# Opening of a split-precision feed-forward layer regrouped into eight chunk steps with transposed tokens and packed early weights

### What is the reference?

```python
mod = jax.nn.silu(c) @ w_ada[l] + b_ada[l]                 # c: 1024, w_ada: 1024 x 9216
sh1, sc1, g1, ... = jnp.split(mod[:, None, :], 9, axis=-1)
u = x * (1.0 + sc1) + sh1                                  # 1024 x 1024
x = layer_norm(ALPHA * x + 0.5 * (1.0 + g1) * swiglu(u, ffn1_wg[l], ffn1_wu[l], ffn1_wd[l]), ...)
# swiglu: (silu(u @ wg) * (u @ wu)) @ wd, wg and wu: 1024 x 2816
```

### Which lines change?

The host now hands in x transposed and cut into 128-feature chunks, the early weights packed by chunk, the bias and norm columns ready made, and wg and wu packed so that a partition's row of a block lies in one piece. The opening has eight steps, one per 128-feature chunk, in the order q = 0 to 3, each with feature half d = 0 and 1. In a step ScalarE and VectorE weigh eight 128x256 pieces, two one-column matmuls sum them, VectorE adds the bias, ScalarE scales and rounds two 128x512 pieces, VectorE takes the rests, and TensorE adds that chunk to all eight plain results (24 matmuls). All eight PSUM banks are open at once; bank 7 lends two columns to the sums, and those two columns of its product are made up in seven small products at the last step. The 64 transposes are gone. Block 1's weights land in a place of their own (the blend temporaries) and are split by GpSimd; GpSimd also makes s1, s2, s3 and s4, which VectorE made before.

```diff
-PLAIN = ("b11", "b12", "b21", "b22")
-SLOT = {(0, "b11"): "t1", (0, "b12"): "b11", (0, "b21"): "b21", (0, "b22"): "t4",
-        (1, "b11"): "t2", (1, "b12"): "t3", (1, "b21"): "b22", (1, "b22"): "t1"}
-OPEN_HALVES = ((0, 0), (1, 0), (0, 1), (1, 1))
+PLAIN = ("b11", "b21", "b12", "b22")
+SLOT = {(0, "b11"): "b11", (0, "b12"): "t2", (0, "b21"): "b21", (0, "b22"): "t4",
+        (1, "b11"): "t3", (1, "b12"): "t1", (1, "b21"): "b22", (1, "b22"): "extra"}
+HALF_OF = {"b11": ("g", 0), "b12": ("u", 0), "b21": ("g", 1), "b22": ("u", 1)}
...
+EARLY_STEPS = tuple((q, d) for q in range(KC) for d in range(2))
+EARLY_CUTS = 2
+EARLY_RING = 4
+CLEARED = EARLY + 1
+SUM_BANK, SUM_AT = 7, HALF - EARLY
+class ByChunks:
+    steps = EARLY_STEPS
+    pieces = tuple((f, what, n) for n in range(len(EARLY_STEPS)) for f in range(2) for what in PLACE)
+    homes = ("a11", "s4", "s3", "a12", "a22", "s1", "s2")
+    def __init__(self):
+        open_0 = [(0, what, n) for n in (0, 1) for what in PLACE]
+        open_1 = [(1, what, n) for n in (0, 1) for what in PLACE]
+        self.opening = open_0 + open_1 + list(self.pieces[4 * len(PLACE):])
...
+    def load_second(self, sp, k):
+        at = 2 * "gu".index(k)
+        sp.dma_start(self.temps[:, at:at + 2, :].rearrange("p d n -> p (d n)"),
+                     self.src[1, :, "gu".index(k), :, :].rearrange("p c n -> p (c n)")).then_inc(self.second_in[k], 16)
...
-    def turn(self, pe, x, uf, m):
-        at, k = divmod(m, KC)
-        t, d = divmod(self.plan.quarters[at], 2)
-        if self.plan.placed_by(m):
-            pe.wait_ge(self.placed, self.plan.placed_by(m))
-        for i in range(4):
-            last = pe.transpose(self.banks[:, self.plan.bank(m), i * P:(i + 1) * P],
-                                x[:, 4 * t + i, (d * KC + k) * P:(d * KC + k + 1) * P], self.ident[:, :])
-        last.then_inc(self.turned, 1)
-    def place(self, act, uf, m, scale, shift):
-        at, k = divmod(m, KC)
-        blk = self.plan.quarters[at]
-        c = blk % 2 * KC + k
-        act.wait_ge(self.turned, m + 1)
-        act.activation(uf[:, blk, k, :], self.banks[:, self.plan.bank(m), :], ACT.Identity, scale=scale[:, c:c + 1],
-                       bias=shift[:, c:c + 1]).then_inc(self.placed, 1)
...
+    def place(self, act, uf, n, t, scale, shift):
+        q, d = self.plan.steps[n]
+        c, u = d * KC + q, uf[:, n, t, :]
+        act.activation(u, u, ACT.Identity, scale=scale[:, c:c + 1], bias=shift[:, c:c + 1]).then_inc(self.placed, 1)
...
-    def make_s1(self, dve, uf, k):
-        dve.wait_ge(self.placed, self.quarter_placed(3, k))
-        dve.wait_ge(self.s_made["s3"], k + 1)
-        dve.wait_ge(self.a_split["a21"], k + 1)
-        dve.tensor_tensor(uf[:, 2, k, :], uf[:, 2, k, :], uf[:, 3, k, :], ALU.add).then_inc(self.s_made["s1"], 1)
...
+        pool.wait_ge(self.placed, self.quarter_placed("a22", k))
+        pool.wait_ge(self.s_made["s3"], k + 1)
+        pool.wait_ge(self.a_split["a21"], k + 1)
+        pool.tensor_tensor(self.blend_place(uf, "s1", k), self.blend_place(uf, "a21", k), self.blend_place(uf, "a22", k),
+                           ALU.add).then_inc(self.s_made["s1"], 1)
...
+    def plain_product(self, pe, f, what, n, cols=slice(0, HALF), first=True):
+        (q, d), t = self.plan.steps[n], int(what[1])
         w = {"g": ("b11", "b21"), "u": ("b12", "b22")}[what[0]][d]
         bank, a, slot = 4 * f + PLACE[what], f"a{t + 1}{d + 1}", SLOT[f, w]
-        pe.wait_ge(self.split if f else self.first_split, PLAIN.index(w) + 1)
-        if d == 0 and bank in self.plan.free:
-            pe.wait_ge(self.placed, self.plan.free[bank])
-        out = self.banks[:, bank, :]
-        for c in range(KC):
-            pe.wait_ge(self.a_split[a], c + 1)
-            cols = slice(c * P, (c + 1) * P)
-            for m, (b, u) in enumerate(((self.b_hi, self.a_hi), (self.b_hi, self.a_lo), (self.b_lo, self.a_hi))):
-                last = pe.matmul(out, b[slot][:, cols], u[a][:, c, :], start=(d == 0 and c == 0 and m == 0),
-                                 stop=(d == 1 and c == KC - 1 and m == 2), skip_group_check=True)
-        last.then_inc(self.made, 1)
-    def open_products(self, pe, first, last):
-        for f, what, d in self.plan.opening[first:last]:
-            self.plain_product(pe, f, what, d)
+        pe.wait_ge((self.first_split, self.second_split)[f], PLAIN.index(w) + 1)
+        pe.wait_ge(self.a_split[a], q + 1)
+        out, rows = self.banks[:, bank, cols], slice(q * P, (q + 1) * P)
+        for m, (b, u) in enumerate(((self.b_hi, self.a_hi), (self.b_hi, self.a_lo), (self.b_lo, self.a_hi))):
+            last = pe.matmul(out, b[slot][:, rows], u[a][:, q, cols], start=(first and n == 0 and m == 0),
+                             stop=(n == len(self.plan.steps) - 1 and m == 2), skip_group_check=True)
+        return last
+    def open_products(self, pe, f, n, modulated, sums):
+        last_step = len(self.plan.steps) - 1
+        if f and n == last_step:
+            pe.wait_ge(modulated, CLEARED * sums)
+            for m in range(last_step):
+                self.plain_product(pe, f, "u1", m, slice(SUM_AT, HALF), False)
+        for what in PLACE:
+            shared = 4 * f + PLACE[what] == SUM_BANK
+            if shared and n < last_step:
+                pe.wait_ge(modulated, CLEARED * sums)
+            cols = slice(0, SUM_AT if shared and n < last_step else HALF)
+            self.plain_product(pe, f, what, n, cols).then_inc(self.made, 1)
...
+        def weights(n):
+            per = DC // EARLY_CUTS
+            for cut in range(EARLY_CUTS):
+                if n >= EARLY_RING:
+                    sp.wait_ge(w_in[n % EARLY_RING][cut], 16 * (n // EARLY_RING))
+                at = slice(cut * per, (cut + 1) * per)
+                sp.dma_start(early_w[n][:, at, :], w_early[n, :, at, :]).then_inc(w_in[n % EARLY_RING][cut], 16)
+        def tokens(n):
+            if n >= EARLY_RING:
+                sp.wait_ge(x_in[n % EARLY_RING], 16 * (n // EARLY_RING))
+            sp.dma_start(uf[:, n, :, :], x_t[n]).then_inc(x_in[n % EARLY_RING], 16)
+        weights(0)
+        sp.dma_start(cols[:, :], packed_cols).then_inc(cols_in, 16)
+        ffn.load_one(sp, 0, "g")
+        tokens(0)
+        ffn.load_one(sp, 0, "u")
+        weights(1)
+        tokens(1)
+        for k in "gu":
+            ffn.load_second(sp, k)
+        for n in range(2, len(steps)):
+            weights(n)
+            tokens(n)
+        ffn.load_next(sp, 1)
...
+        for w in PLAIN:
+            ffn.split_plain(pool, 1, w)
+        for k in range(KC - 1):
+            ffn.make_s3(pool, uf, k)
+            ffn.make_s1(pool, uf, k)
+            ffn.make_s2(pool, uf, k)
+        ffn.make_s3(pool, uf, KC - 1)
+        ffn.mix_weight(pool, 2, 0)
+        ffn.make_s1(pool, uf, KC - 1)
+        ffn.mix_weight(pool, 2, 1)
+        ffn.make_s2(pool, uf, KC - 1)
+        ffn.mix_weight(pool, 2, 2)
+        for k in range(KC):
+            ffn.make_s4(pool, uf, k)
+        ffn.mix_weight(pool, 2, 3)
...
+        def begin_early(n):
+            act.wait_ge(w_in[n % EARLY_RING][0], 16 * (n // EARLY_RING + 1))
+            act.activation(early_part[n], early_w[n][:, 0, :], ACT.Copy, scale=silu_c[:, 0:1]).then_inc(begun, 1)
+        def place_tokens(n):
+            q, d = steps[n]
+            act.wait_ge(modulated, CLEARED * n + EARLY)
+            act.wait_ge(x_in[n % EARLY_RING], 16 * (n // EARLY_RING + 1))
+            for t in range(2):
+                ffn.place(act, uf, n, t, scale, shift)
+                ffn.round_blend(act, uf, f"a{t + 1}{d + 1}", q)
+        begin_early(0)
+        for w in PLAIN[:2]:
+            ffn.round_plain(act, 0, w)
+        place_tokens(0)
+        for w in PLAIN[2:]:
+            ffn.round_plain(act, 0, w)
+        begin_early(1)
+        place_tokens(1)
         for w in PLAIN:
-            ffn.round_plain(act, 0, w)
-        for k in range(KC):
-            ffn.place(act, uf, KC + k, scale, shift)
-            ffn.round_blend(act, uf, "a21", k)
-        for w in PLAIN[:3]:
             ffn.round_plain(act, 1, w)
-        act.wait_ge(modulated, 4)
-        for k in range(KC):
-            ffn.place(act, uf, 2 * KC + k, scale, shift)
-        for k in range(KC):
-            ffn.round_blend(act, uf, "s3", k)
-        ffn.round_plain(act, 1, "b22")
-        for k in range(KC):
-            ffn.place(act, uf, 3 * KC + k, scale, shift)
-        for k in range(KC):
-            ffn.round_blend(act, uf, "a22", k)
+        for n in range(2, len(steps)):
+            begin_early(n)
+            if n % 2:
+                for name in ("s3", "s1", "s2"):
+                    ffn.round_blend(act, uf, name, n // 2 - 1)
+            place_tokens(n)
+        ffn.round_blend(act, uf, "s3", KC - 1)
+        ffn.round_weight(act, 2, "b11")
+        ffn.round_blend(act, uf, "s1", KC - 1)
         ffn.plain_silu(act, 0, 0)
-        for k in range(KC):
```

(178 more changed lines are left out.)

235 lines of the change are left out of this document (113 added, 122 removed).

### What does the profiler show before the change?

How to read it: one execution, slowest core, us unless ns; L and a number is a source line. 1 busy time by engine, 2 the same in 40 slices (tenths; PEclk the granted TensorE clock), 3 DMA queues, 4 the chain that set the end, 5 groups by cost and what they waited for, 6 DMA issues and landing times. The chain is left out here.

```text
span 1124.6 us, 17072 instructions; the slowest of 8 cores (1110.4 to 1124.6 us)
## 1 busy us (share of the span) xinstructions
PE 1058.7 (94%) x4911; PEld 869.8 (77%) x4911; DVE 797.5 (71%) x1108; ACT 506.1 (45%) x880; POOL 339.8 (30%) x292
## 2 busy tenths in 40 slices
PE   2799999999999999989899999999999999979996
PEld 2578788888888888867688787899997557868885
DVE  3776768686877777566756978564735458888897
ACT  0444323232323232233464345353466455768885
POOL 0012657565656565310122000000000222524443
PEclk9989999999999999999888999899999899988888
DMA  8913454545454546377799531065332105399970
GB/s 240 289 40 113 132 188 150 188 151 187 147 183 150 179 143 183 121 224 219 212 289 267 175 130 39 21 137 184 112 79 92 39 1 189 130 317 300 321 260 20
DMA packets 129543, 183.97 MB, mean 164 GB/s; under 512 B 14042, under 2 KB 71834, under 8 KB 129451
## 3 DMA queue, kind: packets, MB, share of 16 engines
q1 hardware_dynamic: 118220, 147.74, 42.6%
q0 software_dynamic: 11232, 35.13, 10.8%
HBM read 168.32 MB, written 12.59 MB: 161 GB/s over the span
## 5 line engine op out<-in xcount | busy, mean ns | idle before, releaser
L1259 DVE SCALAR_TENSOR_TENSOR late_part_late<-ada_rows,far_silu_c,late_part_late 128x1024 f32<-128x1024 f32 x56 | 95.8, 1711 | 45.0 <-DMA ada_rows<-in_w_ada 45.0
L550 ACT ACTIVATE ffn1A_t_hi<-ffn1A_t 128x512 fp32r<-128x512 f32 x80 | 48.4, 627 | 101.8 <-POOL ffn1A_t L542 95.3
L674 PE MATMUL ffn_banks<-ffn1S_s_hi,ffn1A_t_hi 128*128 128x512 f32 x240 | 93.8, 391 | 0.0
L674 PE MATMUL ffn_banks<-ffn1S_s_hi,ffn1A_t_lo 128*128 128x512 f32 x240 | 93.4, 389 | 0.0
L674 PE MATMUL ffn_banks<-ffn1S_s_lo,ffn1A_t_hi 128*128 128x512 f32 x240 | 93.4, 389 | 0.0
L930 PE MATMUL ffn_banks<-ffn1B_d_hi 128*128 128x512 f32 x188 | 76.9, 409 | 4.3 <-DVE ffn1B_d_lo L908 4.1
L570 DVE TENSOR_TENSOR ffn1A_t_lo<-ffn1A_t,ffn1A_t_hi 128x512 fp32r<-128x512 f32 x80 | 73.4, 937 | 9.2 <-ACT ffn1A_t_hi L550 9.2
L930 PE MATMUL ffn_banks<-ffn1B_d_lo,ffn1B_d_hi 128*128 128x512 f32 x188 | 76.2, 406 | 0.0
L930 PE MATMUL ffn_banks<-ffn1B_d_hi,ffn1B_d_lo 128*128 128x512 f32 x188 | 76.2, 405 | 0.0
L542 POOL TENSOR_TENSOR ffn1A_t<-ffn_raw_u,ffn_raw_g 128x512 f32<-128x512 f32 x20 | 28.6, 1430 | 148.6 <-DMA ffn_raw_u<-in_ffn_wu 125.8
L550 ACT ACTIVATE ffn1A_b_hi<-ffn_raw_g 128x512 fp32r<-128x512 f32 x40 | 25.1, 628 | 102.5 <-DMA ffn_raw_g<-in_ffn_wg 75.8
(11 more groups left out here) (499 smaller groups left out, 3084.7 us busy)
## 6 DMA issues: line engine op xcount, KB each, us to landing
ada_rows<-in_w_ada POOLq DMA_DIRECT2D x56, 512.0 KB, 4.7
ffn_raw_g<-in_ffn_wg SPq DMA_DIRECT2D x22, 512.0 KB, 5.6
ffn_raw_u<-in_ffn_wu SPq DMA_DIRECT2D x22, 512.0 KB, 6.7
early_w<-in_w_ada SPq DMA_DIRECT2D x16, 512.0 KB, 9.9
over_values_slot<-in_ffn_wg SPq DMA_DIRECT2D x3, 2048.0 KB, 11.2
hidden<-ffn1A_c SPq DMA_DIRECT2D x22, 256.0 KB, 6.5
hidden<-ffn1A_u SPq DMA_DIRECT2D x22, 256.0 KB, 7.3
ffn1R_pair<-hidden POOLq DMA_DIRECT2D x22, 256.0 KB, 7.5
```

The lines of the kernel that those rows point to most:

```text
L550: act.activation(self.b_hi[w][:, :], self.block_of(w), ACT.Copy).then_inc(self.rounded, 1)
L674: last = pe.matmul(out, b[w][:, cols], u[a][:, c, :], start=(not joins and c == 0 and m == 0), stop=(c == KC - 1 and m == 2), skip_group_c ...
L1259: dve.scalar_tensor_tensor(out=part_late[:, v, :], in0=ada[:, n % 2, :], scalar=silu_c[:, k:k + 1], in1=part_late[:, v, :], op0=ALU.mult, ...
```

### How fast was the old version?

| what | value |
|---|---|
| time of three runs | 1120.29 us (1118.18 to 1121.32) |
| profiled execution | 1124.6 us on the slowest core (core 3); 1110.4 to 1124.6 us over the cores |
| TensorE busy, whole span | 1058.7 us (94%) |
| TensorE busy in 20:30, 30:40, 40:50, 50:60, 60:70, 70:80 us | 7.06, 7.62, 8.40, 7.53, 8.24, 10.00 us |
| granted clock in the same stretches | 1.00, 0.83, 1.00, 0.85, 0.84, 0.97 |
| data moved in 10:20, 20:30, 30:40, 40:50, 50:60 us | 311, 283, 274, 273, 218 GB/s |
| TensorE busy in 100:200, 200:300, 300:400 us | 98.86, 99.97, 100.00 us |
| early weights, x, loads of one plain block | 16 x 512 KB, 4 x 1024 KB, 2 x 512 KB |

### Faster or slower?

Change in run time: +1.7%.

The changed kernel takes 1139.37 us against 1121.32 us for the kernel before (medians of five runs each): the ratio is 1.0166, 95% interval 1.0126 to 1.0206. The ratio leaves out the slow runs, in which the cores of a die were granted a lower clock. It is slower, where 1107 us had been forecast. Block 2 starts at 103.8 us in the median of the eight cores, not at 82 us.

What follows compares the result with a forecast made beforehand. VectorE was to set the opening's period: step 2 ends near 35 us, five periods of 8.1 us reach 76 us, last products about 6 us. Block 2 starts near 82 us, 13.6 us earlier, giving 1107 us, range 1098 to 1115 us.

Steps and rivals of the forecast that it cites:

- not at 82 us: End of the opening: block 2's first blended product was to start near 82 us, 13.6 us earlier than before.
- That VectorE and its hand-overs set the period of a step, not TensorE: Opening steps: VectorE's work and waits take 7.4 us a step; TensorE's 24 matmuls, 5.5 us, fit beneath.
- A weighing of 128x256 was put at 0.39 us by size, and seven with their hand-overs at 3.05 us: VectorE in each opening step: 0.39 us per weighing, scaled by size from a 128x1024 weighing and a 128x512 rest; seven 3.05 us.
- A step of 8.1 us with 0.7 us for GpSimd: Opening period: 7.4 us of VectorE's step plus 0.7 us because GpSimd now works inside the opening.
- sum and bias (0.9): VectorE's chain in each opening step: sum and bias cost about 0.9 us.
- waiting for ScalarE (1.4): VectorE's chain in each opening step: waiting for ScalarE's scaling and rounding costs about 1.4 us.
- two rests (2.0): VectorE's chain in each opening step: two rests with the second's wait cost 2 us.
- the three blend rests of every second step mostly fill waits: VectorE, every second opening step: three blend rests, 2.07 us, mostly fill waits.
- Step 2 done near 35 us: Opening: step 2 waits behind both blocks' weights until about 28 us and ends near 35 us.
- what follows them: After step 7, near 76 us: the last products with the repair of two columns take about 6 us.
- Nothing after block 2's start changes: Everything behind block 2's start stays the same, so the opening's gain of 13.6 us should reach the end.
- The strongest way to the other side, TensorE held at half clock: Opening: matmuls 0.42 us apart, 10.2 us a step, block 2 near 103 us, kernel about 1127 us; chance of slower 0.06.

### Why was the prediction wrong?

It named the right engine and the wrong sizes, and took what follows as untouched. The main cause of the outcome is twofold: the steps' chain on VectorE, with twice the weighing time (39.9 us in place of 19.5 us), starts block 2 8.4 us later, and that start finds VectorE 11 us behind in place of 3.5 us, after which the same products take 12.1 us more. The kernel was forecast at 1107 us and took 1139.37 us against 1121.32 us before (ratio 1.0166, interval 1.0126 to 1.0206).

- **That VectorE and its hand-overs set the period of a step, not TensorE:** right. With the small terms of the opening's products left out, a third of the matmuls, steps still took 9.9 and 11.0 us and block 2 started at 102.5 us in place of 103.8 us. With four of the seven weighings of each step left out it started at 87.3 us.
- **A weighing of 128x256 was put at 0.39 us by size, and seven with their hand-overs at 3.05 us:** this is the step that failed first. One took 0.48 us, back to back 0.57 us, so seven took 4.0 us, 5.0 us beside GpSimd and 8.8 us in step 2. The 0.39 us lies on a line through two different operations, a subtraction of 512 columns (0.69 us) and a weighing of 1024 (1.28 us). All weighings together took 39.9 us, where the larger pieces of before took 19.5 us. This doubled work, on the chain of every step, is the main cause of the longer opening: with four of the seven left out, block 2 started 16.5 us earlier and 8.1 us ahead of the kernel before.
- **A step of 8.1 us with 0.7 us for GpSimd:** steps 3 to 7 took 9.4 to 11.1 us, together 51.6 us and not 40.5 us (core 7). A short step of 9.45 us is 4.0 us of weighings (forecast 3.05), 1.4 us for sum and bias (0.9), 1.6 us of waiting for ScalarE (1.4) and 2.5 us for two rests (2.0). A long one of 11.05 us has 5.0 us of weighings beside GpSimd and 1.8 us for sum and bias. That the three blend rests of every second step mostly fill waits was right: they added about 0.1 us. With GpSimd's operations cut to two columns block 2 started 6.0 us earlier.
- **Step 2 done near 35 us:** it was 45.1 us. The forecast looked only at the transfers. On core 7 this is 10.1 us of the 22 us by which block 2 started later than forecast; the five steps are 11.1 us and what follows them 0.8 us. The sum of step 2 stands behind the products of block 1 for steps 0 and 1 in TensorE's order, which ended at 38.3 us, and GpSimd's rests of block 1 stretched step 2's weighings to 8.8 us at the same time.
- **Nothing after block 2's start changes:** wrong, and worth more than the longer opening itself: the products of blocks 2 to 21 took 396.3 us in place of 384.2 us. All four quarters now end with the last step, so on core 7 VectorE's last rest for block 2 ended 11.2 us after block 2's start (before: 3.5 us); the next block's load and the first late weights wait for that work, and TensorE waited 2 to 6 us near 120 us and in smaller pieces later. In the kernel before, ten extra subtractions on VectorE at that place, together with GpSimd's first late loads put behind one of VectorE's rests, gave products of 392.2 us, against 384.2 us in the trace of the kernel before. That such a start is enough for 8 us is shown; that its length sets the loss is not, as with GpSimd's operations of the opening cut to two columns VectorE was done after 5.3 us and the products still took 393.3 us. The rest of the 12.1 us stays open.
- **The strongest way to the other side, TensorE held at half clock:** it was often held there (matmuls 0.42 us apart, a clock of 0.66 and 0.69 in 40 to 50 and 60 to 70 us), but in steps 3 to 7 that cost the period at most 0.4 us, in the sum's hand-over. That way had block 2 start near 103 us; the measured 103.8 us agrees with it by chance, as with a third of the matmuls it was still 102.5 us.

The changed opening loses 8.4 us at its end and 12.1 us behind it; about 2 us come back in later phases, and the median span of a core in the traced executions grew by 19.2 us (medians of phases need not add up exactly).

### What carries over to other kernels?

Cutting a VectorE chain into smaller steps costs a fixed part per instruction: price a smaller operation from two sizes of the same operation, not from two different ones, with its signals, and multiply by their number. Where a dense phase follows, ask not only when it starts but how much work the other engines still owe at that moment, and which loads wait for it: starts with 11 us of such work gave up 8 to 12 us later, though one with 5 us gave up 9 us too. An engine that idles isn't free if its work slows the one that sets the period.

### What did the runs show of the hardware that was not expected?

- A late start echoes: after one wait of 2 to 6 us, TensorE's small waits of 0.3 to 3 us came back, on some cores over 300 us, although its work per block had not changed. With the late rows' loads cut to 16 columns they were gone on seven of eight cores, and TensorE was busy 100.00 us of 100.
- A multiply-and-add of VectorE took 0.48 us for 256 columns and 1.28 us for 1024: by these two (an estimate), 1.04 ns per column and 0.22 us that a smaller piece doesn't save.
- A wait costs more than its length: after 5.69 us of idling the granted clock was 0.66 over the ten microseconds around it, and after 8.8 us it was 0.54.
- Seven dependent 128x256 operations of VectorE took 4.0 us with GpSimd quiet, 5.0 us beside one of its operations of 1.3 to 1.7 us and 8.8 us where it was busy 8.38 us in 10; moving 1.5 us operations of GpSimd into the steps' idle time made the opening 3.7 us longer.
